# The experts' down products as three fp32r products each, with three experts' weights in SBUF

**Profiler page.** The page is one execution under the profiler, slowest core; times in us unless marked ns, Lnnn a source line. Parts: engine busy times, 40 slices in busy tenths (PEclk is TensorE's granted clock), DMA queues, the critical chain, the costliest instruction groups (busy, mean ns, idle before and its releaser), DMA issues. The chain is left out here.

```text
span 1452.3 us, 15564 instructions
## 1 busy us (share of the span) xinstructions
PE 1241.9 (86%) x5968; PEld 912.1 (63%) x5968; DVE 720.1 (50%) x1087; ACT 499.2 (34%) x704; POOL 109.9 (8%) x85
## 2 busy tenths in 40 slices
PE   5999987887988798889899998994399999999940
PEld 4888765665765576656666666884366666666720
DVE  4511125454545584376322214334666777777715
ACT  4412045354322523453311104331244544545400
POOL 0000000000000000000000000000112323232300
PEclk9999998999999999899999999996599999999975
DMA  5121400101000021211234213213558889899608
GB/s 199 63 102 44 137 4 26 46 7 39 1 30 15 1 73 58 73 37 46 71 102 178 73 37 145 87 58 146 196 187 320 347 313 353 342 366 352 261 32 347
DMA packets 51910, 192.86 MB, mean 133 GB/s; under 512 B 10225, under 2 KB 14594, under 8 KB 38274
## 3 DMA queue, kind: packets, MB, share of 16 engines
q1 hardware_dynamic: 40322, 166.74, 31.4%
q0 software_dynamic: 9216, 16.80, 3.1%
q10 hardware_dynamic: 2304, 8.39, 1.5%
HBM read 175.11 MB, written 33.55 MB: 144 GB/s over the span
## 5 line engine op out<-in xcount | busy, mean ns | idle before, releaser
L1944 DVE TENSOR_TENSOR wguL<-wgu,wguH 128x2048 fp32r<-128x2048 f32 x64 | 145.8, 2283 | 3.0 <-ACT wguH L1904 3.0
L1904 ACT CAST wguH<-wgu 128x2048 fp32r<-128x2048 f32 x64 | 118.8, 1906 | 26.8 <-PEq L1533 26.8
L171 PE MATMUL ps<-hH,gwH 128*128 128x512 f32 x256 | 111.5, 436 | 10.7 <-ACT gs L201 9.5
L1739 PE MATMUL ps<-wdn,avT 128*128 128x512 f32 x256 | 117.8, 603 | 1.9 <-DVE avT L1955 1.9
L1845 PE MATMUL ps<-wguH,hgH 128*128 128x512 f32 x256 | 114.1, 446 | 4.7 <-DVE hgL L1950 4.7
L171 PE MATMUL ps<-hL,gwH 128*128 128x512 f32 x256 | 103.5, 404 | 0.0
L171 PE MATMUL ps<-hH,gwL 128*128 128x512 f32 x256 | 103.3, 404 | 0.0
L1845 PE MATMUL ps<-wguL,hgH 128*128 128x512 f32 x256 | 101.8, 398 | 0.0
L1845 PE MATMUL ps<-wguH,hgL 128*128 128x512 f32 x256 | 101.6, 397 | 0.0
L1783 POOL DMA_INDIRECT y_rows<-ys,row_id x32 | 68.8, 2150 | 245.3 <-DVE ys L1969 238.5
L1739 PEld LDWEIGHTS ps<-wdn,avT 128*128 128x128 f32 x256 | 47.1, 194 | 49.9 <-issue 47.5
(11 more groups left out here) (304 smaller groups left out, 2430.8 us busy)
## 6 DMA issues: line engine op xcount, KB each, us to landing
wgu<-in_w_gate SPq DMA_DIRECT2D x32, 1024.0 KB, 9.3
wgu<-in_w_up SPq DMA_DIRECT2D x32, 1024.0 KB, 12.6
wdn<-in_w_down SPq DMA_DIRECT2D x32, 1024.0 KB, 6.9
xin<-in_x SPq DMA_DIRECT2D x16, 512.0 KB, 3.6
gw<-in_wd SPq DMA_DIRECT2D x16, 512.0 KB, 3.9
w_raw<-in_wqk SPq DMA_DIRECT2D x6, 1024.0 KB, 4.9
wv_raw<-in_wv SPq DMA_DIRECT2D x2, 2048.0 KB, 8.4
gw<-in_wd SPq DMA_DIRECT2D x16, 256.0 KB, 4.5
```

The source lines that it names most:

```text
L171: mm = pe.matmul(ps[:, bank, :], w[n % 2][:, piece], h[:, k, half * HALF:(half + 1) * HALF], start=(k == 0 and m == 0), stop=(k == KD - 1 ...
L1739: mm = pe.matmul(ps[:, 5 + n, :], avT[u][:, c, :], wdn[w][:, c, n * HALF:(n + 1) * HALF], start=(c == 0), stop=(c == 1))
L1904: nc.scalar.copy(wguH[w % 2][:, :, ks, :], wgu[w][:, :, ks, :]).then_inc(wguH_ready, 1)
L1944: nc.vector.tensor_tensor(wguL[w][:, :, ks, :], wgu[w][:, :, ks, :], wguH[w % 2][:, :, ks, :].bitcast(F32), ALU.subtract).then_inc(wguL_re ...
```

**Old kernel.**

| what | value |
|---|---|
| median of three runs | 1457.3 us (1447.73 to 1462.12) |
| profiled execution: its own time, its span | 1454.12 us, 1452.3 us |
| PE, VectorE (DVE), ScalarE (ACT) busy | 86%, 50%, 34% of the span |
| expert stage: the 32 sigmoids start | at 1059.32 to 1388.65 us |
| undisturbed step; a step with a late gather | 10.02 us; up to 14.86 us |
| 1200 to 1350 us: DMA share, granted clock | 0.91 to 0.93, 1.00 |
| PE's waits for gathered rows, 1000 to 1380 us | 19.2 us, 14 times |
| copy of the output rows (DVE, L1969), of the hidden rows (DVE, L1955) | 1.22 us, 0.42 us |

**Task.**

```python
for e in range(N_EXPERTS):                                   # 32
    a = jax.nn.silu(hf @ w_gate[e]) * (hf @ w_up[e])         # (rows, 1024) @ (1024, 256)
    y = y + gates[:, e:e + 1] * (a @ w_down[e])              # (rows, 256) @ (256, 1024)
```

**Patch.** Each down product becomes three fp32r products: ScalarE casts the down weights and the hidden rows to fp32r (`wdnH`, `avTH`), VectorE subtracts (`wdnL` in place of the weights, `avTL`). The copy of the output rows moves from VectorE to ScalarE, between the two halves of ScalarE's weight cast. For the space, three experts' weights are in SBUF in place of four; the code that issues the loads is the same, with WR = 3.

```diff
-        wgu = [at(f"wgu{w}", [P, 2, KD, DE], F32, kb) for w, kb in enumerate((187, 32, 48, 160))]
-        wdn = [at(f"wdn{w}", [P, 2, D], F32, kb) for w, kb in enumerate((64, 72, 112, 120))]
-        WR = 4
+        wgu = [at(f"wgu{w}", [P, 2, KD, DE], F32, kb) for w, kb in enumerate((187, 32, 48))]
+        wdn = [at(f"wdn{w}", [P, 2, D], F32, kb) for w, kb in enumerate((64, 72, 112))]
+        wdnL = [at(f"wdnL{w}", [P, 2, D], F32R, kb) for w, kb in enumerate((64, 72, 112))]
+        WR = 3
...
+            wdnH = [at(f"wdnH{u}", [P, 2, D], F32R, 160 + 8 * u) for u in range(2)]
+            avTH = [at(f"avTH{u}", [P, 2, P], F32R, 120 + u) for u in range(2)]
+            avTL = [at(f"avTL{u}", [P, 2, P], F32R, 122 + u) for u in range(2)]
...
+            def down_split(pe, u):
+                for n in range(2):
+                    cols = slice(n * HALF, (n + 1) * HALF)
+                    for c in range(2):
+                        for m, (a, w) in enumerate(((avTH[u % 2], wdnH[u % 2]), (avTL[u % 2], wdnH[u % 2]),
+                                                    (avTH[u % 2], wdnL[u % WR]))):
+                            mm = pe.matmul(ps[:, 5 + n, :], a[:, c, :], w[:, c, cols],
+                                           start=(c == 0 and m == 0), stop=(c == 1 and m == 2))
+                return mm
...
-                    def second_half(t, w, n):
-                        u = w % 2
+                    def second_half(t):
                         pe.wait_ge(avT_ready, t + 3)
-                        pe.wait_ge(wdn_in[w], n * 16)
+                        pe.wait_ge(wdnL_ready, t + 1)
 
                         pe.wait_ge(ys_ready, t + 1)
-                        down(pe, u, w).then_inc(y_psum, 1)
+                        down_split(pe, t).then_inc(y_psum, 1)
...
+                    def high_weights(e, c):
+                        if c == 0:
+                            act.wait_ge(wgu_in[e % WR], (e // WR + 1) * 32)
+                        ks = slice(c * (KD // 2), (c + 1) * (KD // 2))
+                        nc.scalar.copy(wguH[e % 2][:, :, ks, :], wgu[e % WR][:, :, ks, :]).then_inc(wguH_ready, 1)
+
+                    def high_down(e):
+                        act.wait_ge(wdn_in[e % WR], (e // WR + 1) * 16)
+                        if e >= 2:
+                            act.wait_ge(y_psum, e - 1)
+                        nc.scalar.copy(wdnH[e % 2][:], wdn[e % WR][:]).then_inc(wdnH_ready, 1)
...
+                    def high_hidden(t):
+                        act.wait_ge(avT_psum, t + 1)
+                        if t >= 2:
+                            act.wait_ge(y_psum, t - 1)
+                        nc.scalar.copy(avTH[t % 2][:].rearrange("p c f -> p (c f)"),
+                                       ps[:, 4 + 3 * (t % 2), 0:2 * P]).then_inc(avTH_ready, 1)
+
+                    def take_output(t):
+                        act.wait_ge(y_psum, t + 1)
+                        if t >= 2:
+                            act.wait_ge(ys_stored[t % 2], t // 2 * 16)
+                        nc.scalar.copy(ys[t % 2][:], two(5)).then_inc(ys_ready, 1)
+
                     def step(i, w):
-                        t, u = i * WR + w, w % 2
+                        t = i * WR + w
                         act.wait_ge(gu_psum, t + 1)
 
                         act.wait_ge(av_ready, t + 1)
-                        nc.scalar.activation(sg[u][:], ps[:, 2 + u, 0:DE], ACT.Sigmoid).then_inc(esg_ready, 1)
-                        if before_last(i, w, 1):
-                            high_rows(t + 1, 1 - u)
-                        if before_last(i, w, 2):
-                            high_weights(t + 2, (w + 2) % WR, 0, i + (w + 2) // WR + 1)
...
+                        nc.scalar.activation(sg[t % 2][:], ps[:, 2 + t % 2, 0:DE], ACT.Sigmoid).then_inc(esg_ready, 1)
+                        if t > 0:
+                            high_hidden(t - 1)
+                        if t + 1 < NE:
+                            high_rows(t + 1, (t + 1) % 2)
+                        if t + 2 < NE:
+                            high_weights(t + 2, 0)
+                        if t > 0:
+                            take_output(t - 1)
+                        if t + 2 < NE:
+                            high_weights(t + 2, 1)
+                        high_down(t)
...
+                    def low_down(e):
+                        dve.wait_ge(wdnH_ready, e + 1)
+                        nc.vector.tensor_tensor(wdnL[e % WR][:], wdn[e % WR][:], wdnH[e % 2][:].bitcast(F32),
+                                                ALU.subtract).then_inc(wdnL_ready, 1)
...
-                    def take_hidden(t, u):
-                        dve.wait_ge(avT_psum, t + 1)
-                        nc.vector.tensor_copy(avT2[u], ps[:, 4 + 3 * u, 0:2 * P]).then_inc(avT_ready, 1)
+                    def low_hidden(t):
+                        dve.wait_ge(avTH_ready, t + 1)
+                        nc.vector.tensor_tensor(avTL[t % 2][:].rearrange("p c f -> p (c f)"),
+                                                ps[:, 4 + 3 * (t % 2), 0:2 * P],
+                                                avTH[t % 2][:].rearrange("p c f -> p (c f)").bitcast(F32),
+                                                ALU.subtract).then_inc(avT_ready, 1)
...
                     def step(i, w):
-                        t, u = i * WR + w, w % 2
-                        more = before_last(i, w, 2)
-                        if after_first(i, w):
-                            take_hidden(t - 1, 1 - u)
-                        if before_last(i, w, 1):
-                            low_rows(t + 1, 1 - u)
-                        swiglu(t, u)
-                        if more:
-                            low_weights(t + 2, (w + 2) % WR, 0)
-                        if after_first(i, w):
-                            n = i * (WR // 2) + (w + 1) // 2 - 1
-                            take_output(t - 1, 1 - u, None if isinstance(n, int) and n < 1 else n)
-                        if more:
-                            low_weights(t + 2, (w + 2) % WR, 1)
+                        t = i * WR + w
+                        if t > 0:
+                            low_hidden(t - 1)
+                        if t + 1 < NE:
+                            low_rows(t + 1, (t + 1) % 2)
+                        swiglu(t, t % 2)
+                        if t + 2 < NE:
+                            for c in range(2):
+                                low_weights(t + 2, c)
+                        low_down(t)
```

More of the change, by code:

```diff
@@ L1270, in layer_kernel @@
         x2 = at("x2", [P, T, D], F32, 0)
-        wgu = [at(f"wgu{w}", [P, 2, KD, DE], F32, kb) for w, kb in enumerate((187, 32, 48, 160))]
-        wguL = [at(f"wguL{w}", [P, 2, KD, DE], F32R, kb) for w, kb in enumerate((187, 32, 48, 160))]
-        wdn = [at(f"wdn{w}", [P, 2, D], F32, kb) for w, kb in enumerate((64, 72, 112, 120))]
-        WR = 4
+        wgu = [at(f"wgu{w}", [P, 2, KD, DE], F32, kb) for w, kb in enumerate((187, 32, 48))]
+        wguL = [at(f"wguL{w}", [P, 2, KD, DE], F32R, kb) for w, kb in enumerate((187, 32, 48))]
+        wdn = [at(f"wdn{w}", [P, 2, D], F32, kb) for w, kb in enumerate((64, 72, 112))]
+        wdnL = [at(f"wdnL{w}", [P, 2, D], F32R, kb) for w, kb in enumerate((64, 72, 112))]
+        WR = 3
         wgu_in = [sem(f"wgu_in{w}") for w in range(WR)]
@@ L1679, in layer_kernel @@
         with ExitStack() as st:
-            STEPS = NE // WR
+            wdnH = [at(f"wdnH{u}", [P, 2, D], F32R, 160 + 8 * u) for u in range(2)]
+            avTH = [at(f"avTH{u}", [P, 2, P], F32R, 120 + u) for u in range(2)]
+            avTL = [at(f"avTL{u}", [P, 2, P], F32R, 122 + u) for u in range(2)]
+            wdnH_ready = sem("wdnH_ready")
+            wdnL_ready = sem("wdnL_ready")
+            avTH_ready = sem("avTH_ready")
             wguH = [at(f"wguH{u}", [P, 2, KD, DE], F32R, 80 + 16 * u) for u in range(2)]
@@ L1718, in over_experts @@
             def over_experts(eng, step):
-                for i in range(STEPS):
-                    for w in range(WR):
-                        step(i, w)
+                for t in range(NE):
+                    step(t // WR, t % WR)
             def before_last(i, w, n):
@@ L1835, in first_half @@
                     def first_half(t, w):
-                        u = w % 2
+                        u = t % 2
                         pe.wait_ge(hgL_ready, t + 2)
@@ L1852, in hidden_transposes @@
                         transposes(pe, av2[u], 2, ps[:, 4 + 3 * u, 0:2 * P]).then_inc(avT_psum, 1)
-                    def second_half(t, w, n):
-                        u = w % 2
+                    def second_half(t):
                         pe.wait_ge(avT_ready, t + 3)
-                        pe.wait_ge(wdn_in[w], n * 16)
+                        pe.wait_ge(wdnL_ready, t + 1)
                         pe.wait_ge(ys_ready, t + 1)
-                        down(pe, u, w).then_inc(y_psum, 1)
```

(78 more changed lines are left out.)

**Effect.** Slower: a run takes 5.3% more time than it did.

The kernel after took 1529.3 us (median of 4 runs, 1528.3 to 1532.38) against 1454.57 us before: ratio 1.0528, 95% interval 1.05 to 1.0555. It is slower by about 75 us, where 32 were forecast.

A forecast was written before the change was run, and what follows sets the result against it. It took a two-step loop through the late up load (23.3 us, 11.65 a step) to bound the expert stage: about 359 against 329 us over 31 intervals, plus a us or two of tail, giving 1489 us, range 1467 to 1512.

The forecast's parts named there:

- PE sets the pace before, and the new arithmetic gives it 0.25 us a step.: Expert stage: PE loses eight passes (3.44 us), gains twelve products (2.72 us); of 0.7 us saved, handover takes back about 0.45.
- The new work closes a loop over one step of 11.1 us.: Expert stage, one down product to the next: products, copy, weight cast, two subtractions, hidden rows and handovers take 11.1 us.
- Three buffers and the load behind a down product close a loop over two steps of 23.3 us.: Expert stage: late up load, casts, copy, subtractions, hidden rows, products and handovers take 23.3 us per two steps, 11.65 each.
- products 2.72: Term of both loops: the twelve fp32r down products on PE, 0.227 us between starts, take 2.72 us.
- the up load lands in 12.6 us, of which 3.5 are the backlog of the batch before; I take 9: Two-step loop: up weights land 9 us after issue, from 12.6 us in the earlier profile less some 3.5 of backlog.
- A us or two in the last expert's tail.: After the expert stage's 31 intervals: the last expert's longer tail adds a us or two.
- The case given against the forecast: Expert stage: loads land early, casts overlap better, PE keeps 0.25 us a step: 1443 us; within 1% was given 0.12.

**Why the prediction was wrong in size and right in direction.**

The kernel after took 1529.3 us against 1454.57; the forecast was 1489 us, range 1467 to 1512. The main cause of the measured 75 us is that the gate and up loads are issued too late. With three buffers and SyncE's unchanged program order, the gate and up loads of expert e+1 stand behind a wait for the down products of expert e-3, and ScalarE waits for them 82.4 us in all. Putting only those two issues ahead of the down load took the ratio to the kernel before from 1.0528 to 1.0096: 63 of 77 us, by the ratios. Most of the rest is a new loop over one step (down products, output copy, weight cast, subtractions, hidden rows, down products): with the output copy also moved behind both halves of the weight cast the kernel took 1448.26 us, 0.9951 of the kernel before.

- **"PE sets the pace before, and the new arithmetic gives it 0.25 us a step."** Held, and the gain was put too low. The down products and the first product behind them take 3.1 us, from start to start at full clock, where they took 3.67, and an undisturbed step is 9.65 us in place of 10.02. With three buffers and the early loads in both, the kernel with plain fp32 down products took 1.0124 of the kernel before and the one with split down products and the copy last 0.9951; PE's waits for gathered rows are shorter in it too (11.0 against 20.8 us from 1100 to 1350 us).
- **"The new work closes a loop over one step of 11.1 us."** Right as a mechanism: with the loads early every step is 10.8 us. It was 0.3 too long, mostly because ScalarE copies the output rows in 0.91 us from start to start, where I had used VectorE's 1.22. In the kernel after this loop isn't the longest.
- **"Three buffers and the load behind a down product close a loop over two steps of 23.3 us."** The right loop, mis-sized. One turn measured 26.2 us on average. From the end of the down products to the landed up weights it is 11.8 us, where I had 10; from there to the next down products 9.55 us, where I had 10.6; and from their first start to the issue of the next loads 4.85 us, where I had 2.72. Over the 31 intervals the step was 12.81, not about 11.6: 38 us more.
- **The failed step: "products 2.72", the down products at full clock inside that loop.** I took their time from a stretch where PE hardly ever idled, and put it behind a wait that my own chain made. In the kernel after, 14 groups of down products stand behind gaps of 3.8 to 4.3 us, in every second step, and take 4.6 us on average. In the stretch from 1255.00 to 1260.50 us, behind a gap of 4.01 us, the granted clock was 0.50, the 1.2 GHz level, and the products were 0.43 us apart. With 14 unused products put into 13 of these gaps the clock stayed at 1.00, the turn fell to 24.4 us and the kernel took 1508.25 us: the half clock cost 21 us (by the ratios, 1.0528 to 1.0366, 24 us). The Trainium skill ("TensorE: Matmul & The Clock Gate", section "Part 1: The HAM clock gate") says that an idle array falls to half its rate and then has to be busy for a time before it gets the full rate back; this trace agrees, with 0.50 behind the gap and 0.97 in the 5.5 us that follow.
- **The trace of the kernel before had the price.** Behind PE's wait of 2.93 us for a late gather, the next product starts 4.73 us after the first of the down products, where it starts 3.03 us after it in an undisturbed step; the granted clock from 1106 to 1110 us is 0.77:

```profile
1103.07 1.09 PE L1733 MATMUL ps<-ident,hg 128*128 128x128 f32 x8 [2.93 <-DMA hg<-h_rows,slot_id]
1104.01 5.30 PE L1739 MATMUL ps<-wdn,avT 128*128 128x512 f32 x8
1108.74 0.80 PE L1845 MATMUL ps<-wguH,hgH 128*128 128x512 f32 x1
```

- **The second mis-sized term: "the up load lands in 12.6 us, of which 3.5 are the backlog of the batch before; I take 9".** In this loop it landed about 10.9 us after its issue (10.6 is the median of all 32 loads), although the DMA engines had been busy for only 18% of the 5.5 us ahead of the issue. So less than 2 us of the 12.6 were backlog; the up load is issued behind the down and gate loads of its own batch, which land in 4.9 and 7.4 us. Per turn the products are 2.1 us over the sum, the load 1.8 over, and the casts and subtractions 1.05 under: together the 2.9 us between 23.3 and 26.2.
- **"A us or two in the last expert's tail."** 5.4 us: the last expert's down products wait 5.34 us for the split of their weights and hidden rows, where they waited 1.43 us before, and start at half clock.
- **Left out: three buffers by themselves.** I counted the longer loop as a matter of the new work behind the load. With three buffers and nothing else of the change the kernel took 1499.16 us against 1456.24. The old order on VectorE, too, has the hidden rows behind subtractions that need the late cast.
- **The case given against the forecast (PE stays the pacemaker, 1443 us).** It is nearly what came with both the loads and the copy in another order (1448.26), and not what the change does.

**What to carry to other kernels.**

When a ring of buffers is made smaller, write down for each load which event issues it now, in the order of the issuing queue, and not only which event frees its buffer: a load behind another load's wait inherits that wait. Where a predicted chain leaves PE waiting for as long in each turn as it did here (4 us), look in the trace for products behind such a wait and take their time from there, since they are part of the same loop. A copy that waits for the end of a step should stand behind the work that doesn't, unless something waits for the copy.

**What the runs showed of the hardware that I had not expected.**

- Fourteen unused products in each of 13 gaps made the kernel 21 us faster; the granted clock from 1100 to 1350 us went from 0.91 to 1.00, and the down products behind these gaps from 4.6 us on average to 2.86.
- ScalarE copied 128x1024 fp32 from PSUM in 1.01 us, where VectorE took 1.22 us.
- Loads of 1 MB that are issued together finish one behind the other: in the kernel after, 4.9, 7.4 and 10.6 us from issue to landing for down, gate and up, in the order of their issue. Here the load that was issued last is the one that everything waited for.
- Gathers by GpSimd suffer from SyncE's loads. With three buffers, plain down products and the gate and up loads moved ahead of the down load's wait, and so to 0.9 us ahead of a gather, the gathers landed in 11.2 us, and with the loads in the old order in 5.9 us (medians from 1100 to 1350 us); the DMA share went from 0.80 to 0.88 with it. In the kernel before they landed in 9.5 us. The Trainium skill ("DMA: Bandwidth & Descriptors", section "Issuing engines are not separate DMA queues") says that transfers of all issuing engines run interleaved on the same 16 DMA engines, and these numbers agree with that.
